# Decay matrices by head from the keys in SBUF, with one part of the inversion on GpSimd

## The diff under test

The prep events become half heads: event `e` is head `e // 2` and one half of the 15 chunks, and runs in units 5 to 12. The key products take the normalised keys from SBUF (`abuf`), and chunks with the same source share one (11 products a head where 15 were made). The decay rows are loaded and `nt` stored by head. The projection rotates over 3 PSUM banks where it had 6; the first tap of the key convolution goes from ScalarE to VectorE; the sum of squares, its logarithm and the square buffer become one per head; ScalarE's tables are loaded by hand, by `want`. Sets 0 and 1 are inverted after the last event (set 0 in units 14 to 16, set 1 behind them), set 2 in the chain on VectorE in five steps a link, set 3 in the chain on GpSimd in four. The query silu, sums and scale move into links 0 and 1 of the chain, and the first meeting goes. The ada slices are redistributed: 50 ahead of the chain and 30 in it, where it was 53 and 27.

```diff
-NSTG = 4
+NSTG = 3
+        EVU = (range(0, 8), range(8, NU))
+        KKAT = {0: 0, 1: 1, 2: 1, 3: 0, 4: 2, 5: 3, 6: 4, 7: 5, 8: 0, 9: 1, 10: 2, 11: 3, 12: 4, 13: 4, 14: 3}
...
-        def k_load(sp, u):
-            sp.dma_start(v8(k1[u % 2]), kd[:, :, SRC[u]:SRC[u] + P].rearrange("h p c -> p h c"))
+        half_of = lambda e: (e // 2, e % 2, EVU[e % 2])
+        def gcr_load(sp, e):
+            h, b, us = half_of(e)
+            sp.dma_start(G[b][:, :].rearrange("p (u c) -> p u c", c=P),
+                         gcd[us[0]:us[-1] + 1, h * P:(h + 1) * P].rearrange("u (x c) -> x u c", x=1).to_broadcast([P, len(us), P]))
...
         def prep_pe(pe, e):
+            h, b, us = half_of(e)
+            pe.wait_ge(l_done, h + 1)
+            need(pe, s_["nt_made"], e)
+            a = abuf(h + 1)
+            for at in sorted({KKAT[u] for u in us}):
+                u = next(x for x in us if KKAT[x] == at)
+                x = a[:, SRC[u]:SRC[u] + P]
+                mm = pe.matmul(ps[:, 3 * HALF + at * P:3 * HALF + (at + 1) * P], x, x, start=True, stop=True)
...
         def nt_dve(dve, e):
+            for n, u in enumerate(us):
+                o = 3 * HALF + KKAT[u] * P
+                ins = dve.scalar_tensor_tensor(nt[b][:, hs(n)], ps[:, o:o + P], colu("beta", u, h), G[b][:, hs(n)], ALU.mult, ALU.mult)
...
-                    out = bank(3 * (v % 2) + i, w)
+                    out = bank(bk(v, i), w)          # (3 * v + i) % 3
...
+            if first == 1 and kind(u) == "k":
+                dve.tensor_scalar(a[:, :], p_[:, 0:CV], conv_tap(0, h, 0), None, ALU.mult).then_inc(p_tap, 1)
...
-        EV_SLOT = {11: (None, None, 0)} | {12 + i: (1 + 3 * i, 2 + 3 * i, 3 + 3 * i) for i in range(4)} | {16: (13, 14, None)}
-        ev = lambda v, e: EV_SLOT[v][e] if v in EV_SLOT else None
+        ev = lambda v, b: 2 * (v - 5) + b if 5 <= v < 5 + HEADS else None
-        INV_SLOT = {14: (0, 10), 15: (10, 22), 16: (22, BLK + 1)}
-        INV_N = [2 * (BLK + 1) + min(8 * n, 2 * (BLK + 1)) for n in range(16)]
+        INV_SLOT = {14: [(0, 0, 14)], 15: [(0, 14, 28)], 16: [(0, 28, BLK + 1)], 17: [(1, 0, BLK + 1)]}
+        INV_N = [min(5 * n, BLK + 1) for n in range(len(CHAIN) + 1)]
+        INV_LAST = [min(4 * n, BLK + 1) for n in range(len(CHAIN) + 1)]
...
-            meet(pool, 1)
             for n in range(len(CHAIN)):
                 chain_pool(pool, n)
+                inv_run(pool, pchain, 3, INV_LAST[n], INV_LAST[n + 1])
...
-            meet(act, 1)
             for n in range(len(CHAIN)):
                 chain_act(act, n)
+                if n == 0:
+                    q_act(act)
+                if n == 1:
+                    qsum_act(act)
```

More of the change, by code:

```diff
@@ L113 @@
 C_EDGE = C_DIRU + 2 * NS
[L114 to L119, removed]
+C_EDGB = C_EDGE + NS * 2 * EDGE
+C_BACK = C_EDGB + NS * 2 * EDGE
+C_GUNIT = C_DIRU + 2 * NS
+C_DIRM = C_GUNIT + NU * HEADS
+assert C_BACK + 2 * NS <= C_DNW and C_DIRM + 3 * P <= C_DNW
 ML = {(0, 2): 0, (0, 3): 8, (0, 4): 16, (0, 5): 24, (1, 0): 32, (1, 1): 40, (1, 2): 48, (1, 3): 56, (1, 4): 64, (1, 5): 72}
@@ L244, in build @@
         acc = [put(f"acc{i}", CV) for i in (0, 1)] + acc23
-        sq = [put(f"sq{i}", CV) for i in range(2)]
+        sq, nt1_at = put("sq", CV), put.at
+        nt1 = put("nt1", 7 * P)
+        put.at = nt1_at + 4 * CV + (-4 * CV) % 32
         rs_at = put.at
         rs = put("rs", CV)
+        stg_at = put.at
         astg = [put(f"astg{i}", D) for i in range(NSTG)]
@@ L253, in build @@
         put = Place(prep_at)
[L254 to L264, removed]
+        blk, inv, invt, blkb, invb, invtb = (put(n, BW) for n in ("blk", "inv", "invt", "blkb", "invb", "invtb"))
+        outer, outerb = (put(n, BLK * BLK // 4) for n in ("outer", "outerb"))
+        assert put.at <= rs_at + 4 * CV
+        put = Place(stg_at + NSTG * 4 * D)
+        EVU = (range(0, 8), range(8, NU))
+        KKAT = {0: 0, 1: 1, 2: 1, 3: 0, 4: 2, 5: 3, 6: 4, 7: 5, 8: 0, 9: 1, 10: 2, 11: 3, 12: 4, 13: 4, 14: 3}
+        G = [put(f"decay{i}", len(EVU[i]) * P) for i in range(2)]
+        nt = [put("nt0", 8 * P), nt1]
+        qkt, qdec = (sb(n, BW, stg_at + 4 * BW * i) for i, n in enumerate(("qkt", "qdec")))
+        oT = sb("oT", HEADS * WN, stg_at + 2 * 4 * BW)
+        gincl = sb("decay_incl", 4 * P, grow_at)
+        dirm = [sb("dirm", 4 * P, grow_at + 4 * 4 * P)[:, :], small[:, C_DIRM:C_DIRM + 3 * P]]
+        gu_, gcrow = small[:, C_GUNIT:C_GUNIT + NU * HEADS], const[:, K_REV * P:(K_REV + 1) * P]
         gb_, gt_ = (sb(n, NU * HEADS, rs_at + (2 * GN + i * NU * HEADS) * 4) for i, n in enumerate(("g_back", "g_tmp")))
-        dirm = [small[:, C_DIRM:C_DIRM + P], const[:, K_REV * P:(K_REV + 1) * P]]
         o_v = oT[:, :].rearrange("p (h t) -> p h t", h=HEADS)
@@ L283, in build @@
         ke = [put(f"ke{i}", BW) for i in range(2)]
+        gi0_at = put.at
         gi = [put(f"gi{i}", BW) for i in range(2)]
         assert put.at <= mid, (put.at, mid)
-        invtb = sb("invtb", BW, acc23_at[1] + 640)
         MT, Y, Z = (put(n, BW) for n in ("MT", "Y", "Z"))
@@ L294, in build @@
         astc = [put(f"astc{i}", D) for i in range(NSTG)]
+        SG = put("SG", BW)
         assert put.at <= px_at
-        put = Place(prep_at)
-        SA, SB, SI, SF, SG, SBR = (put(n, BW) for n in ("SA", "SB", "SI", "SF", "SG", "SBR"))
+        SBR = sb("SBR", BW, gi0_at)
+        SA, SB = (sb(n, BW, acc23_at[0] + 4 * BW * i) for i, n in enumerate(("SA", "SB")))
+        SI, SF = (sb(n, BW, stg_at + 2 * 4 * BW + 4 * HEADS * WN + 4 * BW * i) for i, n in enumerate(("SI", "SF")))
         put = Place(low)
@@ L319, in build @@
         wdn = [put(f"wdn{i}", FFN) for i in range(NDN)]
-        assert put.at <= prep_at + 10 * 4 * BW
+        assert put.at <= stg_at + 2 * 4 * BW
         ps = es.enter_context(nc.psum_tensor("ps", [P, 8 * HALF], F32))
@@ L357, in build, with want @@
         g_pe, g_act, g_dve, gc_stored = sem("g_pe"), sem("g_act"), sem("g_dve"), sem("gc_stored")
+        LNEXP, SILU = "natural_log_exp_and_others", "silu_and_others"
+        table = [None]
+        def want(act, name):
+            if table[0] != name:
+                act.preload_act_table_set(name)
+                table[0] = name
         block = es.enter_context(nc.Block())
@@ L469, in build, with sums_pe @@
         kidx = lambda v: v - 1
-        LAG = 2
         aidx = lambda v: v % 4 if v <= HEADS + 1 else 2 + v % 2
         abuf = lambda v: acc[aidx(v)]
+        NBANK = 3
+        bk = lambda v, i: (3 * v + i) % NBANK
+        def sums_pe(pe, v):
+            u = kidx(v)
+            pe.wait_ge(p_sq, u + 1)
+            need(pe, l_read, u)
+            for m, (lo_, lw) in enumerate(VPIECES):
+                mm = pe.matmul(bank(5 + m, lw), ones, sq[:, lo_:lo_ + lw], start=True, stop=True)
+            mm.then_inc(l_made, 1)
         def proj_pe(pe, v):
@@ L478, in proj_pe @@
                 gates_pe(pe, v, i)
[L479 to L480 removed]
                 if v < W_CUT:
[L482 to L483 removed]
+                    need(pe, p_read, 3 * v + i - NBANK + 1)
+                    out = bank(bk(v, i), w)
                     for k in range(KT):
@@ L490, in proj_pe, with sums_act @@
                     mm.then_inc(p_made, 1)
[L491 to L499, removed]
+                if i == 0 and kind(v - 2) == "k":
+                    sums_pe(pe, v - 2)
+                if i and ev(v, i - 1) is not None:
+                    prep_pe(pe, ev(v, i - 1))
+        def sums_act(act, v):
+            u = kidx(v)
+            act.wait_ge(l_made, u + 1)
+            need(act, l_done, u)
+            if u == 0:
+                act.wait_ge(g_pe, 2)
+            lw = VPIECES[0][1]
+            want(act, LNEXP)
+            act.activation(rs[:, :].rearrange("p (m c) -> p m c", c=lw), ps[:, 5 * HALF:8 * HALF].rearrange("p (m c) -> p m c", c=HALF)[:, :, 0:lw],
+                           ACT.Ln, bias=sc(C_EPS)).then_inc(l_read, 1)
+            act.wait_ge(l_read, u + 1)
+            want(act, LNEXP)
+            act.activation(rs[:, :], rs[:, :], ACT.Exp, scale=-0.5).then_inc(l_rs, 1)
         def proj_act(act, v):
@@ L528, in proj_act @@
-                if ev(v, i) is not None:
-                    prep_act(act, ev(v, i))
-            if v < W_CUT and kind(v) != "g":
+                if i == 0 and kind(v - 2) == "k":
+                    sums_act(act, v - 2)
+                if i == 0 and ev(v, 1) is not None:
+                    prep_act(act, ev(v, 1))
+                if i == (1 if kind(v - 1) == "k" else 2) and kind(v - 1) in ("k", "v"):
+                    act.wait_ge(p_conv, v - 1)
+                    a = abuf(v - 1)
+                    want(act, SILU)
+                    act.activation(a[:, :], a[:, :], ACT.Silu).then_inc(p_silu, 1)
+                    if kind(v - 1) == "k":
+                        act.wait_ge(p_silu, v - 1)
+                        need(act, l_made, kidx(v - 1))
```

(200 more changed lines are left out.)

222 lines of the change are left out of this document (101 added, 121 removed).

## The program it belongs to

```python
q, k, v = l2norm(heads[0]), l2norm(heads[1]), heads[2]     # after a 5-tap conv and silu
gc = jnp.cumsum(g.reshape(B, H, N, C), axis=-1)
decay_mat = jnp.where(lower, jnp.exp(jnp.where(lower, diff, 0.0)), 0.0)   # diff = gc_i - gc_j
kk = jnp.einsum('bhncd,bhnmd->bhncm', k, k)
t_mat = jnp.where(strict, beta[..., None] * kk * decay_mat, 0.0) + jnp.eye(C)
sol = lax.linalg.triangular_solve(t_mat, rhs, left_side=True, lower=True, unit_diagonal=True)
...
v_new = u_c - w_c @ S                                      # chunk by chunk, S is the state
S = S * jnp.exp(gl_c) + k_c^T @ v_new
```

## The kernel as it stood

| What | Value |
|---|---|
| median (lowest to highest of 3) | 1174.32 us (1172.88 to 1265.3) |
| the profiled execution: its time, its span | 1170.55 us, 1168.7 us |
| busy PE, DVE, ACT, POOL | 945.6, 705.5, 422.2, 223.9 us |
| busy in 265 to 285 us: PE, DVE, ACT, POOL | 20.00, 18.83, 15.22, 6.38 of 20 us |
| busy in 385 to 405 us: PE, DVE, ACT, POOL | 11.44, 10.43, 8.15, 6.86 of 20 us |
| busy in 505 to 530 us: PE, DVE, ACT, POOL | 6.74, 20.33, 8.91, 0.62 of 25 us |
| granted clock in 265 to 285, 385 to 405, 505 to 530 us | 1.00, 0.74, 0.66 of full speed |

### One profiled run, no edit

One profiled execution on the slowest core, in us unless ns is written; L12 is line 12 of the kernel. 1 busy time (PEld: TensorE's weight loads), 2 busy tenths in 40 slices (PEclk: granted clock), 3 DMA queues, 4 the chain that ended last, 5 costly groups with the idle time before them and its releaser, 6 DMA issues.

```text
span 1168.7 us, 16016 instructions; the slowest of 8 cores (1154.6 to 1168.7 us)
## 1 busy us (share of the span) xinstructions
PE 945.6 (81%) x6278; PEld 870.4 (74%) x6278; DVE 705.5 (60%) x1257; ACT 422.2 (36%) x728; POOL 223.9 (19%) x156
## 2 busy tenths in 40 slices
PE   1936999999678667847886778887978999859998
PEld 0214888888567666837886778887878999859998
DVE  4776899999355497995779787566523331063320
ACT  1257267877365442224242333422222110121110
POOL 0250102212134444004232223234100000000000
PEclk9966999999888878978998888989988999979999
DMA  9902647875577776986644445759299864938824
GB/s 292 310 0 73 198 141 234 260 211 185 172 204 214 210 166 206 280 239 178 162 129 135 124 118 143 243 152 290 69 325 336 257 212 148 338 127 289 299 98 145
DMA packets 143986, 231.15 MB, mean 198 GB/s; under 512 B 51567, under 2 KB 99815, under 8 KB 141863
## 3 DMA queue, kind: packets, MB, share of 16 engines
q1 hardware_dynamic: 141607, 221.74, 61.5%
q10 hardware_dynamic: 2304, 8.39, 2.4%
HBM read 204.70 MB, written 25.39 MB: 197 GB/s over the span
## 4 chain that ended last, share of the span: by engine, by line
PE 49%; DVE 17%; DMA 11%; issue 11%; SPq 4%; ACT 4%; POOL 3%; POOLq 0%; DVEq 0%; ACTq 0%
PE ps L489 10%; PE ps L1118 7%; PE ps L1131 7%; PE ps L1122 7%; DMA xs<-xT 2%; PE ps L912 2%; DMA nt_scratch<-nt 2%; PE ps L941 2%; PE ps L926 2%; PE ps L1592 2%; DMA astc<-ada_t_in 2%; PE ps L919 2%; PE ps L499 2%; DMA astg<-ada_t_in 2%; PE ps L898 1%
## 5 line engine op out<-in xcount | busy, mean ns | idle before, releaser
L489 PE MATMUL ps<-pxh,wh 128*128 128x446 f32 (+1 forms) x408 | 160.0, 392 | 30.3 <-DVE pxl L1454 30.3
L489 PE MATMUL ps<-pxl,wh 128*128 128x446 f32 (+1 forms) x408 | 151.0, 370 | 0.0
L489 PE MATMUL ps<-pxh,wl 128*128 128x446 f32 (+1 forms) x408 | 150.8, 370 | 0.0
L571 DVE SCALAR_TENSOR_TENSOR acc<-pad,small,acc 128x1332 f32<-128x1332 f32 x64 | 124.3, 1943 | 1.5
L489 PEld LDWEIGHTS ps<-pxh,wh 128*128 128x128 f32 x408 | 78.5, 192 | 43.0 <-issue 22.8
L1118 PE MATMUL ps<-wide,wgu 128*128 128x148 f32 (+1 forms) x704 | 94.4, 289 | 12.7 <-DVE wide L1102 12.7
L1118 PEld LDWEIGHTS ps<-wide,wgu 128*128 128x128 f32 x704 | 90.0, 197 | 13.1 <-DVE wide L1102 13.1
L373 POOL TENSOR_TENSOR wl<-wraw,wh 128x1024 fp32r<-128x1024 f32 x17 | 50.6, 2976 | 230.4 <-ACT wh L369 220.4
L1122 PE MATMUL ps<-wide,wgu 128*128 128x148 f32 (+1 forms) x704 | 91.2, 283 | 0.0
L1122 PEld LDWEIGHTS ps<-wide,wgu 128*128 128x128 f32 x704 | 87.3, 192 | 0.0
L1131 PE MATMUL ps<-hid,wdn 128*128 128x148 f32 (+1 forms) x704 | 84.1, 282 | 1.0 <-issue 1.0
(11 more groups left out here) (262 smaller groups left out, 1793.8 us busy)
## 6 DMA issues: line engine op xcount, KB each, us to landing
wgu<-w_units_in SPq DMA_DIRECT2D x49, 1024.0 KB, 6.6
astg<-ada_t_in SPq DMA_DIRECT2D x53, 512.0 KB, 5.7
wdn<-w_down_in SPq DMA_DIRECT2D x16, 1408.0 KB, 12.4
k<-k_scratch SPq DMA_DIRECT2D x30, 512.0 KB, 6.4
astc<-ada_t_in SPq DMA_DIRECT2D x27, 512.0 KB, 8.1
wraw<-w_units_in SPq DMA_DIRECT2D x17, 512.0 KB, 8.0
wqb<-w_units_in ACTq DMA_DIRECT2D x16, 512.0 KB, 11.6
decay<-gc_scratch SPq DMA_DIRECT2D x15, 512.0 KB, 7.7
```

What stands on the lines that cost most here:

```text
L489: mm = pe.matmul(out, wt[v % 2][:, k * P:(k + 1) * P], x, start=k == 0 and n == 0, stop=k == KT - 1 and n == 2)
L571: ins = dve.scalar_tensor_tensor(a[:, :], p_[:, j:j + CV], conv_tap(kv, h, j), a[:, :], ALU.mult, ALU.add)
```

## Measured

The edit cost 5.5% of the run time.

The changed kernel takes 1239.39 us (median), the kernel before 1174.98 us beside it: 1.0548 of its time, 95% interval 1.051 to 1.0587. It is slower by 64 us, where 1105 us was forecast. In some executions one die shows a lower granted clock and the time is up to 8% longer; each of these two medians has one such execution in it, and the ratios and the times of the experiments go by the others.

A forecast was written before the change was run, and what follows sets the result against it. TensorE was to set the pace until the last key head, VectorE after the projection, both alternating in the chain. Terms -76 + 14 + 8 - 7 - 8 = -69 gave 1105 us, between 1070 and 1148.

The forecast's parts named there:

- one gain: Last six units: deleting the key reload and spreading the serial preparation loop shrinks their 171 us gap to about 95, gaining 76.
- one price: Units 5 to 12: added VectorE products, one tap and more GpSimd and ScalarE work cost 14 us in all.
- I put eight units at 2 us more each: +14: Units 5 to 12: 5.1 us of VectorE products, a tap and other work each, fewer ada slices; net +14 us.
- The strongest way to the other side: Units 5 to 12 stretch to 26 us each and set 3's inversion comes late: 1180 us; slower had chance 0.04.
- Its second half: In the chain: GpSimd's inversion of set 3 comes late to the eleventh link, part of the 1180 us case.
- That the waits for nt and for the reloaded keys go: Last six units: TensorE's waits of 27.3 us for nt and 21.9 us for keys lie in the loop moved away; -76.
- the 18.8 of the prediction: Units 5 to 12: the 16.8 us rhythm of the key heads with 2 us more for each unit.
- The handover: After v=13: VectorE sets the pace with convolutions, two set inversions and the query convolution, some 116 us; +8.
- The chain: VectorE does 33 inversion steps instead of 66, GpSimd the others; -8 us together with the extra ada slices' cost.

## Looking back

### Why the prediction was wrong

The forecast of 1105 us stood on one gain and one price: 76 us less in the last six units (a unit is one head's projection), and 14 us more in units 5 to 12, which take over the preparation of the decay matrices. Measured: 1239.39 us, a ratio of 1.0548 (1.051 to 1.0587).

**The step that failed** is "I put eight units at 2 us more each: +14". It summed engine work and left out the round that each half head has to make through one buffer: load, mask, exponential, nt, then the next load. Units 5 to 12 took 31.3 us each where the key heads took 16.8, which is 115 us more, not 14. (Eight times 2 us make 16; the sum has 14.) Units 5 to 16 together took 281 us before (467.3 - 186.3) and were to take 219; they took 317 (519.1 - 202.1).

**The main cause, shown by two runs:** the decay rows were loaded as pieces of 512 B that all 128 partitions read from one place, and landed in a median of 19.3 us (11.5 to 26.1) where rows of 4 KB had landed in 7.7. GpSimd's mask, and behind it the exponential, nt and TensorE, stood for them: of one round of 58.5 us for two units, TensorE's own pieces on the chain of waits were 16.5. With the same rows stored by head, so that one partition's row is one run of up to 4 KB, the landing fell to 9.4 us and the kernel to 1164.43 us, 0.9885 (0.9842 to 0.9928) of the kernel before: 75 us from that one edit, more than the whole loss. With pieces of 512 B kept, but each partition reading its own, from another tensor, so that the values are not the reference's, the loads landed in 7.4 us and the kernel took 1162.61 us (one execution). So neither the size of the pieces nor their number is enough: it takes small pieces that all partitions share.

The Trainium skill, DMA: Bandwidth & Descriptors, section Specifications, gives 512 B as the least transfer for line rate. The run with own pieces shows no loss at that size against rows of 4 KB (7.4 us beside 7.7 and 9.4); the shared pieces, of the same size, took 19.3 us, and there the measurement decides. The same page, Rules for kernel authors, says that a leading broadcast of fewer than 16 copies keeps a transfer to at most that many engines; here 128 copies lead, so by that rule all 16 are used. From 337 to 339 us of the changed kernel, ahead of the next transfer's issue at 339.7 us and with such a load under way until 349 us, the 16 engines were 22.7% busy on average at 37 GB/s; which engines those were, the trace does not tell.

**The strongest way to the other side**, as the prediction put it, was 512-byte pieces of the decay rows, of nt and of the inclusive matrices, with GpSimd's masks slowing VectorE, which would stretch the eight units to 26 us each and end at 1180 us. The decay rows' pieces were right, the size was not (31.3 us a unit), and slower by over 2% had a chance of 0.04. The pieces of the two stores stayed as they were when the row by head gave its 75 us. The masks did not show as the cause: VectorE's nt products took 344 ns where they had taken 341. Its second half did not occur either: from 600 to 850 us no wait of TensorE or VectorE names the blocks of set 3 that GpSimd inverts.

**That the waits for nt and for the reloaded keys go** (-76) was right in kind: before, TensorE waited 27.3 us for nt and 21.9 us for keys from 290 to 465 us; in the changed kernel TensorE waits 1.0 us for nt from 200 to 460 us, and units 13 to 16, now free of the preparation, take 67 us where they had taken 122.5 (467.3 - 344.8). The base was misread, though: the last six units took 180 us by ScalarE's copies (287.3 to 467.3), not 171, since the last value head ends at 467 us and not at 461. And the waits moved to another name. TensorE stood 89.7 us for GpSimd's weight remainder; with that work moved ahead of the second mask its wait was 6.4 us, and 74 us of waiting for ScalarE came in its place.

**What the cheap loads leave.** With the row by head the kernel takes 1164 us, not 1105. By its profile: units 5 to 12 take 23.0 us each in place of the 18.8 of the prediction (34 us); units 1 to 4 end 14 us later than before, which the prediction had not at all; the handover from the last unit to the chain takes 97.6 us where it took 80.4; and the chain gives nothing back. For units 5 to 12, loads of the modulation slices cut to an eighth there gave about 12 us (1151.97 us, intervals that touch), and moving GpSimd's weight remainder between the two masks none (1164.61 us). What sets the 23 us is not settled. The chain of waits of the kernel with the row by head shows one load after the other, with the remainder and one unit of TensorE inside the round (start us, us, what):

```profile
213.91 9.27 DMA decay<-gh_scratch
...
223.25 1.74 POOL decay L780
224.99 2.54 POOL decay L782
227.53 8.98 issue
...
236.54 1.48 POOL decay L780
238.02 1.81 POOL decay L782
239.83 2.31 POOL wl L386
242.14 0.04 issue
242.18 7.10 PE ps L513 x24
...
260.41 9.50 DMA decay<-gh_scratch
```

The two masks of a full half head take 1.74 and 2.54 us here, and took 1.28 and 1.24 us in the changed kernel's round; no run tells why.

**Units 1 to 4.** In ScalarE's timeline of unit 2 the silu of the key before now stands between the unit's second and third copies, and waits 8.7 us for VectorE's convolution, which begins behind the gates at 152.9 us; with 3 PSUM banks in rotation TensorE cannot run ahead. The third copy ends at 166.2 us where it had ended at 154.0. This is read from the traces and was not tried.

**The handover** was sized as some 116 us of VectorE work behind unit 13. That nearly held: with the row by head VectorE made its first product of the chain at 524.0 us, 122 us after unit 13's end at 402.2. In the kernel before it did so at 538.7 us, having waited 9.5 us for TensorE. What was missed is that link 0, the first of the chain, then needed a modulation slice whose load goes out only inside the chain, behind the 16 block loads of set 3: 10.8 us. Without a slice in that link the first VN (a product that each link makes) came 14.7 us earlier and the kernel was no faster (1164.83 us, ratio 0.9895, 0.9852 to 0.9938): GpSimd, now with inversion steps in its order, stood 18.8 us for the blocks of set 3 ahead of the next link's LU, and TensorE 11.8 us for that LU.

**The chain** was to give 8 us for 33 inversion steps fewer on VectorE. From first to last VN it takes 290.2 us before, 297.4 in the changed kernel and 289.8 with the row by head: nothing. VectorE's waits for the modulation slices from 500 to 850 us, before and with the row by head:

```profile
DVE astc L384 <- DMA astc<-ada_t_in: 10.6, 3, 6.5
```

```profile
DVE astc L397 <- DMA astc<-ada_t_in: 49.8, 9, 10.8
```

The chain has 30 slices for 27, the first of them in link 0 where it was link 5, and three staging buffers for four; VectorE waits 39 us more for them. That this took the freed time is read from the traces; no run put the fourth buffer or the old places back.

### What to carry to other kernels

When work is regrouped, look at what each transfer's rows become: a row that was one run can turn into small pieces, and a broadcast of small pieces was here two to two and a half times slower to land (19.3 us beside 9.4 and 7.7), while the same pieces read separately were not. Price a loop through a single buffer by its round, with the landing time in it, and not by the busy time that it adds to each engine; a unit can't be shorter than that round. And where a wait names an engine that does little, follow its own idle time back before changing its order.

### What the runs showed of the hardware

- Copying 7 or 8 rows of 512 B from one place in HBM to 128 partitions took 11.5 to 26.1 us (10.8 to 26.8 with GpSimd's order changed). One run of 3.5 or 4 KB from one place took 5.4 to 13.0 (4.7 to 14.4 in the kernel before), and 512 B pieces from separate places 4.9 to 10.0. While such a load with shared pieces was nearly alone the 16 engines were 22.7% busy on average. Whether a few engines carried it, making the descriptors was slow, or reading one place was slow, was not told apart.
- Transfers issued behind such a load on the same queue landed late as well: a key store, two modulation slices and a weight load issued from 197 to 202 us took 22.5 to 23.4 us, where the slices took a median of 6.9 us over the kernel.
